# A two-layer trunk on eight cores: the first layer's output projection on the weights as loaded

### What does this kernel compute?

```python
def reference(x, mem, ...):                       # x 1 x 512 x 1024, all float32
    for i in range(2):
        h = rms_norm(x, ln_mix[i])
        proj = h @ w_in                           # 1024 -> 1792
        tok = gmlp_spatial_gating(...)            # layer 0: 768 wide; layer 1: windowed attention
        cross = memory_cross_attention(...)       # 256 wide, 256 memory tokens
        x = x + jnp.concatenate([tok, cross], axis=-1) @ w_out      # 1024 x 1024
        h = rms_norm(x, ln_mlp[i])
        x = x + jnp.square(jax.nn.relu(h @ w_up[i])) @ w_down[i]    # 1024 -> 4096 -> 1024
```

### What does the change do?

The eight pieces of the output projection of the first layer are no longer split: TensorE multiplies them in fp32 as loaded, one matmul for each tile of 128 inputs in place of three. The mixed values are copied once, by ScalarE, to `mix0` in fp32, and `mix_hi`, `mix_lo` and VectorE's subtractions are gone. `SPLITS` leaves these pieces out, so the split slots go on to the pieces of the up part, and the calls of `splits.through` between the steps of the memory attention name pieces of UP0_0 and UP0_1. The raw slots of the eight pieces now come free when TensorE has used them.

```diff
-SPLITS = [n for n in NAMES if POS["#" + n] < POS["DN0_1"]]
+WHOLE = ("OUT0_0", "OUT0_1")
+LAST_SPLIT = sum(POS["#" + n] < POS["DN0_1"] for n in NAMES)
+SPLITS = [n for n in NAMES[:LAST_SPLIT] if n.split(".")[0] not in WHOLE]
...
-LATE = (N_SPLIT + RAW + LOAD) // LOAD
+LATE = (LAST_SPLIT + RAW + LOAD) // LOAD
...
-        mix_hi, mix_lo = hid_hi[:, KT * MT:KT * MT + KT, :], hid_lo[:, KT * MT:KT * MT + KT, :]
...
+        mix0 = v3(sq, KT)
...
             def make_hi(h, name):
-                wait_loaded(act, h)
+                wait_loaded(act, PIECES[name][0])
                 if h >= SPLIT:
-                    wait_used(act, NAMES[h - SPLIT])
+                    wait_used(act, SPLITS[h - SPLIT])
...
-            splits.through("OUT0_0.0")
+            splits.through("UP0_0.0")
             release(act.activation(u0[:, N:], ready("P3", True)[:, 0:TOK - N], ACT.Gelu, scale=r_bc), "P3")
-            splits.through("OUT0_1.1")
+            splits.through("UP0_0.2")
...
-            def mix_part(name, tiles, width, dst, at_=0):
-                b = ready(name, True)
-                act.activation(dst[:, tiles, at_:at_ + width], v3(b[:, 0:(tiles.stop - tiles.start) * width],
-                                                                  tiles.stop - tiles.start),
-                               ACT.Copy).then_inc(mix_hi_done, 1)
+            def mix_part(name, tiles):
+                n = tiles.stop - tiles.start
+                release(act.activation(mix0[:, tiles, :], v3(ready(name, True)[:, 0:n * P], n), ACT.Copy), name)
...
-            splits.through("OUT0_1.2")
-            mix_part("GT_1", slice(3, 6), P, mix_hi)
+            splits.through("UP0_1.0")
+            mix_part("GT_1", slice(3, 6))
...
-            splits.through("OUT0_1.3")
-            mix_part("XO", slice(QT, QT + XT), P, mix_hi)
-            splits.through("UP0_0.3")
+            splits.through("UP0_1.1")
+            mix_part("XO", slice(QT, QT + XT))
...
(VectorE)
-            mix_lo_part("GT_0", slice(0, 3), P, mix_hi, mix_lo)
-            splits.through("OUT0_1.0")
             dve_read("P3", True)
             gate("SV_1", 2)
-            splits.through("OUT0_1.1")
+            splits.through("UP0_0.1")
...
-            mix_lo_part("GT_1", slice(3, 6), P, mix_hi, mix_lo)
-            splits.through("OUT0_1.2")
-            splits.through("OUT0_1.3")
-            mix_lo_part("XO", slice(QT, QT + XT), P, mix_hi, mix_lo)
-            splits.through("UP0_0.1")
+            splits.through("UP0_0.3")
+            splits.through("UP0_1.1")
...
                 x_lo(f"XT1_{i}", 2 * i, C_MLP[0], xg_hi, xg_lo, lax=True)
-                if i >= 2:
-                    splits.through(f"UP0_0.{i}")
...
(TensorE)
-                    ins = project3(mix_hi, mix_lo, o[h], names(f"OUT0_{h}", i, i + 1), i == 0, i == 3,
-                                   lambda k: wait_read(pe, source[k]))
+                    name = f"OUT0_{h}.{i}"
+                    w = as_loaded(name)
+                    for n, k in enumerate(PIECES[name][1]):
+                        wait_read(pe, source[k])
+                        ins = pe.matmul(o[h], mix0[:, k, :], w[:, n, :], start=k == 0, stop=k == KT - 1)
+                    used(ins, name)
```

More of the change, by code:

```diff
@@ L183 @@
 NP = len(NAMES)
-SPLITS = [n for n in NAMES if POS["#" + n] < POS["DN0_1"]]
+WHOLE = ("OUT0_0", "OUT0_1")
+LAST_SPLIT = sum(POS["#" + n] < POS["DN0_1"] for n in NAMES)
+SPLITS = [n for n in NAMES[:LAST_SPLIT] if n.split(".")[0] not in WHOLE]
 N_SPLIT = len(SPLITS)
 NTH_SPLIT = {n: i for i, n in enumerate(SPLITS)}
-assert SPLITS == NAMES[:N_SPLIT]
 LAST_OF = {"P0.5": "A0", "P1.3": "A1", "M0.3": "M0_1", "MK.1": "MK_1", "MV.1": "MV_1", **ENDS_WIDE}
@@ L423, in build @@
         dve_step, act_step, pool_step = sem("dve_step"), sem("act_step"), sem("pool_step")
-        xt_hi, hid_hi_done, mix_hi_done, mem_hi_done, mem_lo_done = (
-            sem(n) for n in ("xt_hi", "hid_hi_done", "mix_hi_done", "mem_hi_done", "mem_lo_done"))
+        xt_hi, hid_hi_done, mem_hi_done, mem_lo_done = (
+            sem(n) for n in ("xt_hi", "hid_hi_done", "mem_hi_done", "mem_lo_done"))
         ones_set, fold_set, mem_squared, x_squared = (
@@ L520, in make_lo @@
             eng.wait_ge(w_hi_done, h + 1)
-            eng.tensor_tensor(part(w_lo, h % SPLIT, name), part(w_raw, raw_slot(h), name),
+            eng.tensor_tensor(part(w_lo, h % SPLIT, name), part(w_raw, raw_slot(PIECES[name][0]), name),
                               part(w_hi, h % SPLIT, name).bitcast(F32), ALU.subtract).then_inc(w_lo_done, 1)
@@ L619, in make_hi @@
             def make_hi(h, name):
-                wait_loaded(act, h)
+                wait_loaded(act, PIECES[name][0])
                 if h >= SPLIT:
-                    wait_used(act, NAMES[h - SPLIT])
-                act.activation(part(w_hi, h % SPLIT, name), part(w_raw, raw_slot(h), name),
+                    wait_used(act, SPLITS[h - SPLIT])
+                act.activation(part(w_hi, h % SPLIT, name), part(w_raw, raw_slot(PIECES[name][0]), name),
                                ACT.Copy).then_inc(w_hi_done, 1)
@@ L724, in cross_exp @@
                 release(ins, name)
-            def mix_part(name, tiles, width, dst, at_=0):
-                b = ready(name, True)
-                act.activation(dst[:, tiles, at_:at_ + width], v3(b[:, 0:(tiles.stop - tiles.start) * width],
-                                                                  tiles.stop - tiles.start),
-                               ACT.Copy).then_inc(mix_hi_done, 1)
-            mix_part("GT_0", slice(0, 3), P, mix_hi)
+            def mix_part(name, tiles):
+                n = tiles.stop - tiles.start
+                release(act.activation(mix0[:, tiles, :], v3(ready(name, True)[:, 0:n * P], n), ACT.Copy), name)
+            mix_part("GT_0", slice(0, 3))
             for i in range(2):
                 cross_exp(f"XS_{i}", 2 * i, 2)
-            splits.through("OUT0_1.2")
-            mix_part("GT_1", slice(3, 6), P, mix_hi)
+            splits.through("UP0_1.0")
+            mix_part("GT_1", slice(3, 6))
             for m in range(MT):
@@ L1221, in piece @@
             def piece(name):
-                h = PIECES[name][0]
+                h = NTH_SPLIT[name]
                 pe.wait_ge(w_lo_done, h + 1)
```

### What does the profiler show before the change?

The page is one execution under the profiler, slowest core; times in us unless marked ns, Lnnn a source line. Parts: engine busy times, 40 slices in busy tenths (PEclk is TensorE's granted clock), DMA queues, the critical chain, the costliest instruction groups (busy, mean ns, idle before and its releaser), DMA issues.

```text
span 307.1 us, 3488 instructions; the slowest of 8 cores (301.7 to 307.1 us)
## 1 busy us (share of the span) xinstructions
PE 270.8 (88%) x1273; PEld 175.8 (57%) x1273; DVE 171.9 (56%) x278; ACT 156.6 (51%) x246; POOL 1.5 (1%) x7
## 2 busy tenths in 40 slices
PE   4799999898999999999999999987999999655562
PEld 4368668566788888888888845963333333111110
DVE  0689999989799999996999215264011000000001
ACT  2599982866798888899987033483100000000000
POOL 0000000000000000010000000000000000000000
PEclk9999999999999999999999999999999999999999
DMA  7999999999989999999999999999999999999951
GB/s 130 329 332 328 339 312 347 335 343 299 333 281 284 316 348 343 340 343 344 344 323 355 340 314 343 349 330 348 340 351 330 352 342 336 308 311 299 302 218 35
DMA packets 16080, 96.66 MB, mean 315 GB/s; under 512 B 1920, under 2 KB 2432, under 8 KB 5824
## 3 DMA queue, kind: packets, MB, share of 16 engines
q1 hardware_dynamic: 16064, 96.45, 95.1%
HBM read 96.18 MB, written 0.26 MB: 314 GB/s over the span
## 4 chain that ended last, share of the span: by engine, by line
PE 52%; DMA 24%; DVE 14%; SPq 4%; issue 2%; ACT 1%; DVEq 0%; ACTq 0%
DMA w_raw<-in_W 17%; PE bank L1272 11%; PE bank L1236 11%; PE bank L1238 10%; PE bank L1237 10%; DMA w_raw_late<-in_W 7%; DVE w_lo L521 4%; PE bank L1550 3%; SPq L554 2%; PE bank L1524 2%; PE bank L1482 1%; DVE hid_lo L885 1%; DVE work L975 1%; DVE work L981 1%; DVE small L902 1%
## 5 line engine op out<-in xcount | busy, mean ns | idle before, releaser
L521 DVE TENSOR_TENSOR w_lo<-w_raw,w_hi 128x1024 fp32r<-128x1024 f32 (+1 forms) x92 | 106.0, 1195 | 5.9 <-ACT w_hi L623 5.6
L623 ACT ACTIVATE w_hi<-w_raw 128x1024 fp32r<-128x1024 f32 (+1 forms) x92 | 92.7, 1040 | 11.2 <-PE bank L1238 8.2
L1236 PE MATMUL bank<-w_hi,xg_hi 128*128 128x512 f32 (+1 forms) x96 | 38.0, 396 | 2.0 <-DVE w_lo L521 1.6
L1236 PE MATMUL bank<-w_hi,hid_hi 128*128 128x512 f32 x96 | 38.5, 401 | 0.7 <-issue 0.6
L1238 PE MATMUL bank<-w_lo,hid_hi 128*128 128x512 f32 x96 | 37.5, 390 | 0.0
L1237 PE MATMUL bank<-w_hi,hid_lo 128*128 128x512 f32 x96 | 37.5, 390 | 0.0
L1237 PE MATMUL bank<-w_hi,xg_lo 128*128 128x512 f32 (+1 forms) x96 | 36.6, 382 | 0.0
L1238 PE MATMUL bank<-w_lo,xg_hi 128*128 128x512 f32 (+1 forms) x96 | 36.6, 381 | 0.0
L1272 PE MATMUL bank<-w_raw,hid 128*64 128x512 f32 x72 | 17.4, 601 | 13.8 <-DMA w_raw<-in_W 13.8
L1201 DVE SCALAR_TENSOR_TENSOR x<-bank,small,x 128x256 f32<-128x256 f32 x2 | 0.9, 480 | 47.5 <-PE bank L1272 47.5
L1272 PE MATMUL bank<-w_raw,xg 128*64 128x512 f32 x104 | 23.4, 596 | 0.0
(11 more groups left out here) (218 smaller groups left out, 293.3 us busy)
## 6 DMA issues: line engine op xcount, KB each, us to landing
w_raw<-in_W SPq DMA_DIRECT2D x65, 1024.0 KB, 14.2
w_raw_late<-in_W SPq DMA_DIRECT2D x14, 1024.0 KB, 24.5
w_raw<-in_W SPq DMA_DIRECT2D x8, 512.0 KB, 30.7
w_raw_late<-in_W SPq DMA_DIRECT2D x6, 512.0 KB, 22.0
w_raw<-in_W SPq DMA_DIRECT2D x2, 768.0 KB, 12.4
w_raw<-in_W SPq DMA_DIRECT2D x4, 256.0 KB, 8.3
memT<-in_memT_d SPq DMA_DIRECT2D x1, 1024.0 KB, 16.2
w_raw<-in_rows_d SPq DMA_DIRECT2D x1, 768.0 KB, 27.8
```

Of the source, the lines that this page charges most:

```text
L521: eng.tensor_tensor(part(w_lo, h % SPLIT, name), part(w_raw, raw_slot(h), name), part(w_hi, h % SPLIT, name).bitcast(F32), ALU.subtract).t ...
L623: act.activation(part(w_hi, h % SPLIT, name), part(w_raw, raw_slot(h), name), ACT.Copy).then_inc(w_hi_done, 1)
L1236: pe.matmul(o, hi, wh, start=start, stop=False)
```

### How long did it take before?

| | |
|---|---|
| time, median of 3 runs | 310.03 us (308.21 to 310.41) |
| profiled execution | 308.99 us, span of its slowest core 307.1 us |
| TensorE, matmul | 270.8 us busy, 88% of the span |
| VectorE, ScalarE | 171.9 us (56%), 156.6 us (51%) |
| the splits: VectorE, ScalarE | 92 instructions each, mean 1195 ns and 1040 ns |
| DMA, weight queue | 96.45 MB, 95.1% of the span |
| SyncE's waits for `make_lo` before a load | 118.5 us in 45 waits |
| granted TensorE clock, mean of each core | 0.987 to 1.000 |

### Faster or slower?

New time over old: 1.0081, so slower.

The changed kernel takes 311.63 us (310.65 to 313.15, 12 runs) against 309.65 us (308.0 to 310.42, 12 runs) for the kernel before on the same chip: a ratio of 1.0081, 95% interval 1.0059 to 1.0103. It is slower, by 2.0 us between the medians and by about 2.5 us by this ratio, which is the measure used from here on.

A forecast was written before the change was run, and what follows sets the result against it. The prediction took the weight stream to bound the end. Idle DMA time that goes away, 1.6 us by share or 2.4 us by rate, was taken as 2 us: 310.0 - 2.0 = 308.0 us, range 305.8 to 310.5 us.

The forecast's parts named there:

- the weight stream sets the end: From 110 to 260 us DMA is 100% busy at 340 to 343 GB/s; TensorE's lead isn't worth its length.
- fp32 saves TensorE 4.5 us: Output projection, first layer: one fp32 matmul at 0.43 us a tile against 0.72 before, about 4.5 us over sixteen tiles.
- the up part starts 4 us earlier: After the output projection, the up part should start about 4 us earlier, with six pieces split and waiting.
- the freed splits fill the hole at 85 to 95 us: Raw slots wait there for late VectorE splits; the idle DMA time that goes away is 1.6 to 2.4 us, taken as 2.
- the late release is the way to a slower kernel: Projection's raw slots come free some 3 us later; with the queue nearly empty, the stream loses 3 us before winning 2: 311.0.

### Why was the prediction wrong?

**What made the kernel slower.** The raw slots (where a load puts its weights) of the eight pieces of the output projection come free only when TensorE has multiplied them, and one fp32 matmul, a tile of 128 inputs by 512 columns, takes 0.885 us where the three fp32r matmuls before took 0.70 us. SyncE issues its loads in order, so four of them go out 4.5 to 7.9 us late, the weight stream falls from 311.6 to 286.4 GB/s between 60 and 110 us (mean of the eight cores), and since it is full from 110 to 260 us, it never makes that up. That the starved stream is the cause, and not TensorE's time as such, is shown by the changed kernel with two more pairs of slots for that stretch: TensorE was as slow, the up part (the first layer's next matmuls) started at 87.0 us against 87.1 without that edit, the stream ran at 323.0 GB/s, and the time was 0.9965 of the kernel before in place of 1.0081.

**That the weight stream sets the end: right.** The changed kernel with the two more pairs of slots, and the changed kernel that computes only 256 of the 512 columns of each panel, had the same stream (323.0 and 323.6 GB/s) and up parts starting at 87.0 and 81.2 us. They took 0.9965 and 0.9977. A lead of 5.8 us of TensorE was worth nothing that the intervals show, and by them at most about 1.2 us, an estimate.

**That fp32 saves TensorE 4.5 us, at 0.43 us a tile: the step that failed.** The prediction priced one fp32 tile at 0.43 us. It takes 0.885 us, twice that, and over the 16 tiles the change costs TensorE 2.6 us (14.04 against 11.46 us). The figure came from a row of the second layer with 16 matmuls of half the width in 3.46 us. The profile records an fp32 matmul twice, so the row holds eight: one piece of four input tiles, for two tiles of memory. The rows alone could have shown it: the page counts 64 matmuls at that line, and the program has 32. The Trainium skill, "FP8 and Floating Point Precision", section "TensorE Precision Notes", says that true FP32 takes four passes through the PE array. One fp32r matmul of the projection took 5.62 / 24 = 0.234 us; with that for a pass, an estimate by that page is 0.94 us for four passes. The trace agrees within 6%: 0.885 us.

**That the up part starts 4 us earlier: wrong by the same step.** It starts 2.5 us later (87.1 against 84.6 us, medians of the cores). With only 256 of the 512 columns computed, a tile took 0.47 us, about what the prediction assumed. There the up part started 3.4 us earlier than in the kernel before, and the time was 0.9977 (0.9933 to 1.0022), an interval that holds the predicted 308.0 / 310.0 = 0.9935 at its lower end only. Between that and the changed kernel's 1.0081 lies only the length of a tile, with the late release in both.

**That the freed splits fill the hole at 85 to 95 us, worth about 2 us: the mechanism right, the 2 us not shown.** The up pieces were split early, and from 90 us on the changed kernel's share is 1.00. With 256 columns the stream moved 343 GB/s from 90 to 110 us, where the kernel before moved 310, and from 70 to 90 us as much as before (305 against 306). That is 1.9 us of stream at 340 GB/s, but the time was 0.9977, 0.7 us, with 1 inside the interval. With two more pairs of slots, which filled the stream from 70 to 90 us as well, the time was 0.9965, or 1.1 us (0.3 to 1.9). The same slots in the kernel before, which splits those pieces late, gave a stream no fuller (309.5 GB/s) and 0.9983, an interval that holds 1.

**That the late release is the way to a slower kernel, at 311.0 us: the right mechanism, left out of the sum.** The raw slots now come free at TensorE's use and not at the split. Put into the kernel before by itself, with TensorE's work unchanged, that gave 1.0064 of before, about 2.0 us; the sum had it at nothing. Its condition, a queue nearly empty, was there: the load just ahead of these had itself been held back for 8.9 us by the last matmuls of the spatial gating. The prediction named the condition and didn't read the row that tells it. It put the delay of the loads at 3 us; they went out 3.9 to 6.3 us later with the old matmuls and 4.5 to 7.9 us later with the fp32 ones. That its 311.0 us lies near the measured 311.63 is in part luck, as it counted the release alone and no slower tile. With tiles as short as it thought, the same late release did no harm that the runs can show (0.9977 with 256 columns).

**What isn't settled.** How the 2.5 us divide between release and tile length has no single answer, as the two costs alone don't add. In the kernel before, the late release by itself gave 1.0064 and the fp32 matmuls by themselves 1.0100, and the changed kernel with both has 1.0081. Both delay the same loads, and the changed kernel also lacks the late splits that the other two still have. That reading of why they don't add is argued from the times of the loads, not tested by itself.

### What carries over to other kernels?

When a kernel is bound by a stream through a ring of slots, price a change first by when each slot comes free and in which order the loads wait, and only then by engine time: with in-order loads, one slot held longer stops ready ones behind it. Dropping a copy of a tile saves an engine's time but binds the landing slot to the consumer, which here cost 2.0 us by itself. Before taking a time per instruction from a row, count the instructions that the program issues at that line against the row's count.

### What did the runs show of the hardware?

An fp32 matmul of 128 x 128 by 512 columns took 0.885 us, and three fp32r matmuls of the same size 0.70 us, both at the full granted clock: here a product split in three was the faster one on TensorE. In the last group of eight a tile took 0.87 us. With 256 columns it took 0.47 us. In the profile each fp32 matmul stands as two records, of 0.60 us mean for 512 columns, which overlap (14.4 us of busy time for 16 matmuls in 32 records).

A sudden supply didn't make up for the starved stretch. Four loads issued within 2.68 us at 85 us brought the share back to 1.00 from 90 us on, at 280 and then 326 GB/s. The 25 GB/s lost on average over 50 us are 1.26 MB, or 3.7 us at 340 GB/s; the two profiled executions differ by 3.2 us (312.18 against 308.99), and the ratio over all runs is worth about 2.5 us.
